# Compression's first layer with its operands exchanged: block inputs stationary in four column groups, weights moving, partial sums folded

**Profile.** How to read it: one execution, slowest core, us unless ns; L and a number is a source line. 1 busy time by engine, 2 the same in 40 slices (tenths; PEclk the granted TensorE clock), 3 DMA queues, 4 the chain that set the end, 5 groups by cost and what they waited for, 6 DMA issues and landing times.

```text
span 1735.0 us, 22224 instructions
## 1 busy us (share of the span) xinstructions
PE 1718.3 (99%) x8444; PEld 1418.0 (82%) x8444; DVE 1019.4 (59%) x1415; ACT 839.0 (48%) x1091; POOL 107.7 (6%) x137
## 2 busy tenths in 40 slices
PE   8999999999999999999999999999999999999999
PEld 6888887788888888888888888888887888888887
DVE  5444755754556444768667445554447686674553
ACT  5344555643444344566554434443445665544342
POOL 2000200200003000110011000020001100110000
PEclk9999999999999999999999999999999999999999
DMA  7554542455457555534334554575555343345542
GB/s 280 191 206 178 177 162 90 151 201 194 172 191 228 191 202 177 179 122 146 122 122 170 191 197 171 192 227 192 198 176 183 121 147 122 122 170 186 202 169 97
DMA packets 69310, 299.85 MB, mean 173 GB/s; under 512 B 5328, under 2 KB 7568, under 8 KB 44016
## 3 DMA queue, kind: packets, MB, share of 16 engines
q1 hardware_dynamic: 66608, 291.62, 48.3%
q0 software_dynamic: 2624, 7.15, 1.6%
HBM read 297.71 MB, written 1.05 MB: 172 GB/s over the span
## 4 chain that ended last, share of the span: by engine, by line
PE 98%; DVE 1%; ACT 1%; DMA 0%; issue 0%; POOL 0%; SPq 0%; ACTq 0%
PE ps L543 13%; PE ps L541 13%; PE ps L542 13%; PE ps L605 9%; PE ps L607 9%; PE ps L606 9%; PE ps L813 6%; PE ps L815 6%; PE ps L814 5%; PE ps L562 2%; PE ps L563 2%; PE ps L589 2%; PE ps L903 1%; PE ps L349 1%; PE ps L569 1%; PE ps L565 1%
## 5 line engine op out<-in xcount | busy, mean ns | idle before, releaser
L259 DVE TENSOR_TENSOR w_lo<-raw,w_hi 128x2048 fp32r<-128x2048 f32 x275 | 624.7, 2290 | 215.0 <-ACT w_hi L252 214.6
L252 ACT ACTIVATE w_hi<-raw 128x2048 fp32r<-128x2048 f32 x275 | 520.3, 1913 | 57.9 <-PE ps L815 31.3
L541 PE MATMUL ps<-w_hi,aT_hi 128*128 128x512 f32 x960 | 379.4, 395 | 0.0
L543 PE MATMUL ps<-w_hi,aT_lo 128*128 128x512 f32 x960 | 374.6, 390 | 0.0
L542 PE MATMUL ps<-w_lo,aT_hi 128*128 128x512 f32 x960 | 373.9, 389 | 0.0
L699 ACT ACTIVATE tmp<-ps,stats 128x256 f32<-128x256 f32 x132 | 62.6, 474 | 579.0 <-PE ps L543 569.5
L742 DVE TENSOR_TENSOR tmp<-tmp,ps 128x256 f32<-128x256 f32 x132 | 55.7, 422 | 338.5 <-ACT tmp L699 338.4
L543 PEld LDWEIGHTS ps<-w_hi,aT_lo 128*128 128x128 f32 x960 | 180.1, 188 | 38.4
L542 PEld LDWEIGHTS ps<-w_lo,aT_hi 128*128 128x128 f32 x960 | 180.5, 188 | 36.0
L541 PEld LDWEIGHTS ps<-w_hi,aT_hi 128*128 128x128 f32 x960 | 180.3, 188 | 35.7
L605 PE MATMUL ps<-w_hi,act_hi 128*128 128x512 f32 x528 | 207.0, 392 | 0.0
(11 more groups left out here) (300 smaller groups left out, 1789.5 us busy)
## 6 DMA issues: line engine op xcount, KB each, us to landing
raw<-in_ffn_units SPq DMA_DIRECT2D x197, 1024.0 KB, 4.9
raw<-in_w_in SPq DMA_DIRECT2D x34, 1024.0 KB, 5.3
raw<-in_w_gate SPq DMA_DIRECT2D x24, 1024.0 KB, 5.2
raw<-in_w_out SPq DMA_DIRECT2D x12, 1024.0 KB, 4.9
qk_t<-in_nsa_cmp_w POOLq DMA_DIRECT2D x8, 512.0 KB, 5.6
raw<-in_w_br_b SPq DMA_DIRECT2D x4, 1024.0 KB, 4.9
raw<-in_w_br_a SPq DMA_DIRECT2D x2, 1024.0 KB, 4.9
raw<-in_w_br_c SPq DMA_DIRECT2D x2, 1024.0 KB, 4.9
```

Source lines behind the costliest of these rows:

```text
L252: nc.scalar.activation(w_hi[w][:, :], raw[k][:, :], ACT.Copy).then_inc(hi_ready, 1)
L259: nc.vector.tensor_tensor(w_lo[w][:, :], raw[k][:, :], w_hi[w][:, :].bitcast(F32), ALU.subtract)\
L541: nc.tensor.matmul(dst, aT_hi[:, a, toks], hi[:, k, :], start=a == 0, stop=False)
L543: last = nc.tensor.matmul(dst, aT_lo[:, a, toks], hi[:, k, :], start=False, stop=a == KC - 1)
```

**Starting point.**

| what | value |
|---|---|
| time, median of 3 | 1736.12 us |
| profiled execution: its own time | 1737.12 us |
| profiled execution: span | 1735.0 us |
| TensorE matmul busy | 1718.3 us, 99% |
| TensorE weight loads busy (overlap the matmuls) | 1418.0 us, 82% |
| VectorE busy | 1019.4 us, 59% |
| ScalarE busy | 839.0 us, 48% |
| GpSimd busy | 107.7 us, 6% |
| chain that ended last: TensorE, VectorE, ScalarE | 98%, 1%, 1% |
| compression's first layer (L1795): matmul records | 128, 15.5 us busy |

**Computes.**

```python
def nsa_compress(x, pe, w1, w2):
    # x: (B, S, G, d) -> (B, Nc, G, d); blocks of 32 tokens with stride 16
    ...
    blocks = blocks + pe[None, None, :, None, :]
    flat = blocks.transpose(0, 1, 3, 2, 4).reshape(B, nc, G, NSA_CMP_LEN * d)
    return jax.nn.silu(flat @ w1) @ w2

kc = rms_norm_2(nsa_compress(k_cmp, pe[0], w1[0], w2[0]), k_norm[0])
vc = nsa_compress(v_cmp, pe[1], w1[1], w2[1])
```

**Modification.** The block inputs, padded from 30 to 32 columns with zeros, become the stationary operand, and the piece of `w1` moves, 128 columns. Piece j goes to column group j % 4, which is rows 32 (j % 4) and following of the result, so that four partial sums stand on the 128 partitions. ScalarE copies them to SBUF. Two matmuls against four identities of 32 stacked on each other (`cmp_fold`, a new piece of the constant table, loaded by GpSimd's queue) add the four and transpose the sum back to hidden x blocks. This fold stands between the halves of tile(3, 1). VectorE's and ScalarE's items are reordered to fit.

```diff
+    fold = np.tile(np.eye(32), (4, 1))
-    table = np.concatenate([v for v in cols.values()] + [(j >= t) * NEG], axis=1).astype(np.float32)
+    table = np.concatenate([v for v in cols.values()] + [(j >= t) * NEG, fold], axis=1).astype(np.float32)
...
-        cmp_in = gate_or_gain[:, 1, 2048:3008].rearrange("p (a j c) -> p a j c", a=2, j=16)
+        cmp_in = gate_or_gain[:, 1, 2048:3072].rearrange("p (a j c) -> p a j c", a=2, j=16)
+        cmp_fold = proj[:, 1, DIN + 3 * HD + 32:DIN + 3 * HD + 64]
+        cmp_parts = ptb[:, 0:2 * P]
...
+            pool.dma_start(cmp_fold, A["const_table"][:, n_const + P:n_const + P + 32]).then_inc(loaded, 16)
+            nc.gpsimd.memset(cmp_in[:, :, :, 2 * NB:32], 0.0).then_inc(ev("cmp_in_zeroed", ph)[0], 1)
...
                 for i in range(4 * k, 4 * k + 4):
                     a, j = i // 16, i % 16
-                    mm = nc.tensor.matmul(ps[:, CMP_BANK, a * 2 * NB:(a + 1) * 2 * NB], cmp_w1[:, a, j, :],
-                                          cmp_in[:, a, j, :], start=j == 0, stop=j == 15)
+                    rows_ = slice(32 * (j % 4), 32 * (j % 4) + 32)
+                    mm = nc.tensor.matmul(ps[rows_, CMP_BANK, a * P:(a + 1) * P], cmp_in[:, a, j, :],
+                                          cmp_w1[:, a, j, :], start=j < 4, stop=j >= 12, tile_position=(0, 32 * (j % 4)))
                 if k == KC - 1:
-                    mm.then_inc(ev("hidden_ready", ph)[0], 1)
+                    mm.then_inc(ev("hidden_parts", ph)[0], 1)
+
+            def fold():
+                wait(pe, "hidden_copied", ph)
+                for a in range(2):
+                    mm = nc.tensor.matmul(ps[:, CMP_BANK, 2 * P + 32 * a:2 * P + 32 * (a + 1)],
+                                          cmp_parts[:, a * P:(a + 1) * P], cmp_fold, start=True, stop=True)
+                mm.then_inc(ev("hidden_ready", ph)[0], 1)
...
+            wait(pe, "cmp_in_zeroed", ph)
             wait(pe, "cmp_in_ready", ph)
             tile(3, 0, hidden)
...
-            tile(3, 1)
+            quarter(3, 1, 0)
+            fold()
+            quarter(3, 1, 1)
...
             evac(3, 0)
+            wait(act, "hidden_parts", ph)
+            nc.scalar.activation(cmp_parts, ps[:, CMP_BANK, 0:2 * P], ACT.Copy).then_inc(ev("hidden_copied", ph)[0], 1)
+            evac_items(act, st, sb_items, 0, 4)
+            ahead(8)
             wait(act, "hid_clamped", ph)
             nc.scalar.activation(cmp_sig, cmp_sig, ACT.Exp, scale=-1.0).then_inc(ev("hid_exp", ph)[0], 1)
-            evac_items(act, st, sb_items, 0, 4)
-            ahead(8)
             evac(3, 1)
...
             top_k(0, 1)
+            evac_items(dve, st, sb_items, 1, 4)
             wait(dve, "hidden_ready", ph)
-            hid = ps[:, CMP_BANK, 0:4 * NB].rearrange("p (a c) -> p a c", a=2)
+            hid = ps[:, CMP_BANK, 2 * P:2 * P + 64].rearrange("p (a c) -> p a c", a=2)[:, :, 0:2 * NB]
             nc.vector.tensor_scalar(cmp_sig, hid, -80.0, None, ALU.max).then_inc(ev("hid_clamped", ph)[0], 1)
-            evac_items(dve, st, sb_items, 1, 4)
```

More of the change, by code:

```diff
@@ L1752, in pool_mix2_loads @@
             pool.dma_start(cmp_gain, A["nsa_k_norm_2"][l, 0].partition_broadcast(P)).then_inc(loaded, 16)
+            n_const = consts.shape[1]
+            pool.dma_start(cmp_fold, A["const_table"][:, n_const + P:n_const + P + 32]).then_inc(loaded, 16)
+            nc.gpsimd.memset(cmp_in[:, :, :, 2 * NB:32], 0.0).then_inc(ev("cmp_in_zeroed", ph)[0], 1)
         def pool_mix2(pool, chain, ph):
@@ L2142, in dve_mix2 @@
             ix_add(0)
-            dve.wait_ge(sem("mix2_loaded"), 16 * 14 * (li + 1))
+            dve.wait_ge(sem("mix2_loaded"), 16 * 15 * (li + 1))
             wait(dve, "pairs_ready", ph)
```

**After the run.** New time over old: 0.9976, so close to no change.

The kernel now takes 1732.15 us (median of 18 runs, 1731.35 to 1734.16), against 1736.26 us before (18 runs, 1735.85 to 1738.38). The ratio is 0.9976 with a 95% interval of 0.9969 to 0.9983, so the change saves 4.1 us, by the interval 3.0 to 5.4 us. The forecast was 1730.3 us, from a net saving of 5.7 us.

What follows compares the result with a forecast made beforehand. TensorE was taken to bound the kernel: sixteen blocks at 0.43 us less save 6.9 us, the fold adds 1.2 us, net 5.7 us less, giving 1730.3 us, range 1726.5 to 1734.3.

Steps and rivals of the forecast that it cites:

- net saving of 5.7 us: Whole kernel: 6.9 us less from sixteen blocks, 1.2 us more for the fold in both layers, net 5.7 us less.
- TensorE bounds the kernel where the change acts: In tile(3, 0) TensorE never stops; wide contraction steps and compression blocks follow one another, the block costing 0.89 us, sixteen times.
- The block was to take 0.37 us: Four compression matmuls, eight records, behind each contraction step of tile(3, 0): 0.37 us instead of 0.80 us.
- 0.48 us, by matmuls in two column groups: Eight records of 128 columns at the pace of the L1814 transposing matmuls, 30 ns per 64 columns: 0.48 us.
- 0.19 us, by matmuls in four row groups: Eight records at the pace of the L1786 matmuls, 24 ns per 128 columns: 0.19 us.
- its extra 0.09 us: Wide step behind each block in tile(3, 0): takes 0.78 us instead of 0.69, and this 0.09 us stays.
- a block saves 0.43 us: Each compression block in tile(3, 0): 0.43 us less on TensorE, with the 0.09 us behind it kept.
- 6.9 us: Saving on TensorE from all sixteen compression blocks of the two layers, at 0.43 us each: 6.9 us.
- The fold was to cost 0.6 us per layer: Two added fold matmuls per layer, four records: 0.4 us plus about 0.2 us wait, 1.2 us in both layers.
- The 0.2 us set aside for its wait: TensorE's wait before the fold matmuls: about 0.2 us, estimated as the 0.09 us behind a block, doubled.
- Over 4 us were to remain: Hidden values, ready at 756.96 and wanted at 767.65, come perhaps 6 us later, so over 4 us of margin remain.
- not 6 us: VectorE was to finish the hidden values perhaps 6 us later than before.

**Why the forecast had the direction and missed part of the size.**

The main cause of the outcome: with the inputs as 32-column stationary operands in four column groups, four compression matmuls (eight records) run side by side and take 0.36 us of TensorE instead of 0.80 us, in a kernel where TensorE is 99% busy. With the operands exchanged in the same way but all matmuls in one column group, the block took 0.99 us and the kernel 1743.7 us, 0.34% slower than the kernel before timed beside it (1737.8 us); with two groups 0.56 us and 1736.8 us, level with it; with four groups the change is 0.24% faster. The exchange and the narrower weight loads alone gain nothing; the overlap of the groups is the gain.

Point by point:

- TensorE bounds the kernel where the change acts. Right: between two fixed points TensorE saves 2.23 us in each of the two layers, 4.5 us together; the medians differ by 4.1 us with an interval of 3.0 to 5.4 us.
- The block was to take 0.37 us. The number is right (0.36 us), but by luck. It was chosen between 0.48 us, by matmuls in two column groups, and 0.19 us, by matmuls in four row groups, as if four column groups overlapped in part. In fact they overlap fully: each takes its two records in 0.21 us, at about 0.107 us a record, which is what one group alone took. The other 0.14 us is lost at the end of the block, where the weight loader stands idle for 0.20 us before it loads full-width weights. With all 32 matmuls of a layer in one place, eight records took 0.235 us and the kernel 1728.65 us, 0.54% faster than before.
- The wide matmul behind a block was to keep its extra 0.09 us and nothing else was to be paid, so that a block saves 0.43 us. This is the step that failed: the sum had a cost behind the block and none ahead of it. The wide matmul ahead of each block grew from 0.23 to 0.32 us, because the block's first weights were not loaded under it: the weight loader idled 0.35 us there. So a block saves 0.34 us, sixteen of them 5.4 us instead of 6.9 us. When the same exchanged matmuls used 128 stationary columns, the idle and the 0.09 us ahead were gone.
- The fold was to cost 0.6 us per layer. It costs 0.36 us and 0.09 us behind it, 0.9 us in both layers instead of 1.2 us. The 0.2 us set aside for its wait was not needed: ScalarE's copy had been done for 3.0 us, and the fold's full-width weights load under the matmul ahead.
- Over 4 us were to remain before TensorE asks for the hidden values. Right: 5.4 us remain, and TensorE never waits for them. The way there was different: against TensorE's step ahead of the first block the hidden values come 3.0 us later, not 6 us, and TensorE asks for them 2.23 us earlier, which the forecast left out.

The sum by the trace is 5.4 less 0.9, 4.5 us. The missed 1.5 us ahead of the blocks and the 0.3 us gained on the fold account for the difference from 5.7 us. (1736.12 less 5.7 is 1730.4 us; the forecast's 1730.3 us is 0.1 us off its own sum.)

The idle could have been read from the kernel before. There the first weight load behind a wide matmul came after 0.35 to 0.36 us of "issue" where it was for matmuls of 32 rows, of two column groups, of 64 rows or of 30 stationary columns (the last four rows below), while full-width transposes in the same place had no idle (the first row):

```profile
720.55 0.59 PEld L863 LDWEIGHTS ps<-consts,proj 128*128 128x128 f32 x4
...
726.99 0.54 PEld L1786 LDWEIGHTS ps<-tmp 32*128 32x128 f32 x16 [0.35 <-issue]
730.85 1.02 PEld L1814 LDWEIGHTS ps<-consts,proj 128*64 128x64 f32 x32 [0.36 <-issue]
760.47 1.39 PEld L1707 LDWEIGHTS ps<-o_all 64*128 64x128 f32 x16 [0.35 <-issue]
767.65 0.13 PEld L1833 LDWEIGHTS ps<-proj,small 128*30 128x30 f32 x2 [0.35 <-issue]
```

The Trainium skill's page "TensorEngine Tiling (Array Packing)", section "Key Properties", says that tiles operate independently and that changing the tiling mode drains the engine. The traces agree with both: 0.107 us per record of each group's own queue, and 0.35 us and 0.20 us of idle weight loader at each change from and to full width.

**What to carry to other kernels.**

Moving few columns saved nothing here: with weights of 128 columns eight records took 0.80 us when 30 columns moved, and 0.80 us when 128 did. That the weight load sets this price for the 30 columns is likely, but not shown. Exchanging the operands paid only where the narrow stationary operands went to four different column groups in turn; with one group it was slower than before, with two level. Price the change of array shape on both sides of such a block, about 0.09 us ahead of it and 0.14 us at its end here, and put as many small matmuls as possible between two changes: four at a time gained 4.1 us, 32 at a time about 9 us (1728.65 against 1737.8 us). To find that price in a trace, look at idle of the weight loader marked as issue and at the starts of the matmuls around it, not at matmul durations: the wide matmul ahead of a block shows 0.39 us before and after the change.

**What the runs showed of the hardware that was not expected.**

With moving data of 128 rows and 32-bit floats, four column groups overlapped completely: with all 32 matmuls of a layer in one place, 64 records of 128 columns started within 1.67 us (1.95 less 0.28 us for the last), 26 ns each, where one group took about 0.107 us a record, that is fourfold. Each change from full width to column groups kept the first weight load from running ahead (0.35 us of idle), and each change back did so for 0.20 us.
